# The opening of a fused decoder layer on 8 cores: another weight set in the opening loop, the variance in one pass, and modulation tiles with a lead of two

## The chip, the cores and the metric

The kernel runs on all 8 cores of one Trainium2 chip, in two dies of four. Each core computes 128 of the 1024 tokens of the output and shares nothing with the others. The metric is the device time in microseconds of the slowest core. Engines are named as in the profile: TensorE (PE, with its weight loads PEld), VectorE (DVE), ScalarE (ACT), GpSimd (POOL) and SyncE (SP), which issues most transfers.

## The reference

One decoder layer, D_MODEL 2048, 1024 tokens, all in float32:

```python
ada = c @ w_ada + b_ada;  shift, scale, gate = split(ada, 3)
h = layer_norm(x) * (1 + scale) + shift          # layer_norm without weights
fq, fk, fv, flog, sq, sk, sv, g_fox, g_swa, m_fox, m_swa = split(h @ w_in)
o_fox = forgetting_attention(fq, fk, fv, log_sigmoid(flog + b_f))   # 8 heads of 128, causal
o_swa = sliding_window_attention(sq, sk, sv, sinks)                 # 16 heads of 64, window 128
merged = sigmoid(m_fox) * ((o_fox * silu(g_fox)) @ w_br_fox) + sigmoid(m_swa) * ((o_swa * silu(g_swa)) @ w_br_swa)
out = layer_norm(ALPHA * x + gate * (merged @ w_out)) * ln_g + ln_b
```

## The kernel before

**Layout.** A core needs K and V of all 1024 tokens and everything else of its own 128 only. It gets x turned, as 16 tiles (KD) of 128 features by 1024 tokens, its own tokens last. Float32 products of full precision are made from three products of rounded halves: an operand is split into a high part (`_hi`, a cast to fp32r on ScalarE) and a low part (`_lo`, the difference, on VectorE), and TensorE adds hi x hi, hi x lo and lo x hi.

**Statistics.** x comes as 8 transfers of 1 MB, two tiles each (`x_loaded`). TensorE sums the tiles over features by products with `ones` (L1300) as they land, ScalarE copies the sums, two products spread the mean over all partitions (L1305), VectorE subtracts it from the 16 tiles (L920), ScalarE squares each (L660), TensorE sums the squares (L1311). One-column products bring the variance into [128, 8] (L1318), a few small operations make 1/std (`r8`), eight products spread it (L1325) into `stat_b`. Modulation sums of the first tiles stand between these on TensorE.

**Modulation.** `ada(k)` (L1269) makes shift and scale of tile k with 32 records of products from a 2 MB tile of `w_ada`, in one row form; ScalarE copies the row (`row_copy`, L648), `row_fold(k)` (L1290) turns it into two columns and VectorE adds the bias (L964, signal `row_mod`). The 16 weight tiles go through 4 slots (`ADA_SLOT`). Two of these, and the squares, lie where `h_hi` is later written, so the later tiles have fewer slots. ADA_LEAD is 5: in step k of TensorE's loop stand `ada(k+5)` and `row_fold(k+5)`. The first four are made ahead (`early_fold`).

**The opening loop over 16 tiles.** Per tile k: VectorE makes (x - mean) * scale / std of tile k+1 (`scaled`, L944), ScalarE adds shift and rounds it to `h_hi` (L675), VectorE makes `h_lo` of tile k (L952). The opening weights of tile k come in two chunks: A (K and V of head 0 and half of Q, 768 columns, L633 and L956) and B (the other half of Q, 512 columns, L641 and L959). VectorE's step ends with the modulation of tile k+4. TensorE's step k waits for `h_lo_ready` and the low part of A, then: K unit (6 products of 512 columns), V unit (6), three products for Q into W0, `ada(k+5)`, three for Q into SB, two for the forget gate's first half, `row_fold(k+5)`. The forget gate's second half (`forget_b`, 32 products, L1336) follows the loop.

**Behind the opening.** An order written out in `make_schedule` alternates K and V units of heads 1 to 7 (4 pieces of 24 products each) with pieces of the own-token jobs (`OWN_JOBS`), and hangs the attention steps of each head, the forget gate's 31 small steps (`fg`, during K of head 1) and the gate sums on them. Weights stream as 512 KB pairs through `w_raw`. All queues are in order; each engine waits on counting semaphores.

Of the kernel before, what the change touches and what calls it, by code (L numbers as in the profile page):

```python
# [50 lines left out]
A_COLS, B_COLS = 2 * P + HALF, HALF  # L51
START_CHUNKS = 2 * KD
# [4 lines left out]
ADA_EARLY = 4  # L57
ADA_LEAD = 5

ADA_SLOT = [k % 4 if k < 12 else (0, 1, 3, 0)[k - 12] for k in range(KD)]  # L60
# [4 lines left out]
OWN_JOBS = ["gf0", "gf1", "sq0", "sq1", "sk", "sv", "gs0", "gs1"] + [f"m{n}" for n in range(8)]  # L65
# [8 lines left out]
def make_schedule():  # L74
# [15 lines left out]
    units = [(kind, h, c) for h in range(1, FOX_HEADS) for kind in "KV" for c in range(UNIT_PIECES)]  # L90
# [8 lines left out]
    for n, (unit, width) in enumerate(zip(units, groups)):  # L99
        kind, h, c = unit  # L100
        h -= 1
        early, late = [], []
        if h == 0 and kind == "K":
            late = [("fg", i) for _ in range(8) for i in [next(fg, None)] if i is not None]
        elif kind == ("V" if h == 0 else "K"):
            early = {1: [("v_turn", h, 1)]}.get(c, [])
            late = {0: [("v_turn", h, 0)], 1: [("scores", h)], 2: [("p_turn", h), ("k_out", h + 1)] if h == 0 else [("p_turn", h)],
                    3: [("p_v", h)] if h == 0 else [("k_out", h + 1), ("p_v", h)]}[c]
        if kind == "V" and c == UNIT_PIECES - 1:
            late = late + [("v_out", h + 1)]  # L110
        put(unit)
        if 1 <= h <= 4:
            r = 2 * (4 * (kind == "V") + c)
            put(("gate", h - 1, r))
            put(("gate", h - 1, r + 1), *([("gate_out", h - 1)] if r == KD - 2 else []))
# [26 lines left out]
for _p, (_item, _tasks) in reversed(list(enumerate(SCHEDULE))):  # L142
    ALL[_p + STAGE_LATER][1].extend([("stage",) + t for t in _tasks if t[0] in ("own_out", "gate_out")])
# [7 lines left out]
STAGED = [t for _, tasks in ALL for t in tasks if t[0] in ("own_out", "gate_out")]  # L151
# [10 lines left out]
for _k in range(-START_CHUNKS, len(ITEMS) // 2):  # L162
# [36 lines left out]
def stream_arrays(w_in, w_ada, w_br_fox, w_br_swa, w_out):  # L199
# [11 lines left out]
    def own_cols(job, c):  # L211
# [6 lines left out]
        base = {"gf": C_GF + n, "sq": C_SQ, "gs": C_GS}.get(job[:2], C_MF + n)  # L218
# [17 lines left out]
    start_a = np.concatenate([win[:, :, C_FK:C_FK + P], win[:, :, C_FV:C_FV + P], win[:, :, C_FQ:C_FQ + HALF]], axis=2)  # L236
    start_b = np.ascontiguousarray(win[:, :, C_FQ + HALF:C_FQ + 2 * HALF])
# [3 lines left out]
    return main, start_a, start_b, flog, ada_tiles  # L241
# [14 lines left out]
def build(nc):  # L256
# [7 lines left out]
    w_start_a = dram_in("w_start_a", (KD, P, A_COLS))  # L264
    w_start_b = dram_in("w_start_b", (KD, P, B_COLS))
# [13 lines left out]
    with ctx:  # L279
# [12 lines left out]
        open_hi_a, open_lo_a = [[t[:, i * A_COLS:(i + 1) * A_COLS] for i in range(2)] for t in (flat_hi, flat_lo)]  # L292
        open_hi_b, open_lo_b = [t[:, 2 * A_COLS:2 * A_COLS + B_COLS] for t in (flat_hi, flat_lo)]
# [9 lines left out]
        var8 = sb("var8", [P, 8])  # L303
        std8 = sb("std8", [P, 8])
# [76 lines left out]
        with ExitStack() as s:  # L381
# [33 lines left out]
        early_rows = [work[:, 0, HALF:], work[:, 1, HALF:]]  # L415
        ada_row = [w_raw[:, i, A_COLS:] for i in range(2)]
# [5 lines left out]
        T = ctx.enter_context(nc.psum_tensor("turn_bank", [P, HALF], F32))  # L422
        y_banks = (U[:, 2, :], U[:, 3, :], W0[:])

        names = """ones_ready ident_ready mask_ready pick_ready sel_ready mean_summed part_copied mean_ready centered squared sq_summed
            var_summed var_ready std_ready r_small r_spread r_ready t_ready h_hi_ready h_lo_ready ada_summed early_copied early_folded
            early_mod row_copied row_folded row_mod flw_ready
# [78 lines left out]
        with nc.Block() as block:  # L506
# [104 lines left out]
            def _(act):  # L611
# [249 lines left out]
                for p in range(AHEAD):  # L861
                    split_hi(p)
# [759 lines left out]
```

## Time and profile before

| | us |
|---|---|
| three timed runs | 977.42, 980.08, 980.42 (median 980.08) |
| the profiled execution, its own time | 975.42 |
| its span on core 0, the slowest | 973.6 |
| spans of the 8 cores | 958.1 to 973.6 |
| TensorE busy | 857.1 (88%) |
| VectorE busy | 526.1 (54%) |
| ScalarE busy | 413.8 (42%) |
| GpSimd busy | 94.8 (10%) |
| moved by transfers | 196.09 MB, mean 201 GB/s |

The profile is of one execution, on the slowest core. A busy share is a mean over stages of different kinds, so the stages have to be read apart. The end of a matmul record is modelled. The mean granted clock of TensorE is 0.936 to 0.968 on the eight cores, where 1 is 2.4 GHz and 0.5 is 1.2 GHz.

### The profile page before, as it was taken

How to read it: one execution, taken by the hardware profiler on the slowest of the kernel's cores; microseconds unless marked ns; L12 is line 12 of the kernel's file. 1: busy time of each engine (PE TensorE's matmuls, PEld its weight loads, DVE VectorE, ACT ScalarE, POOL GpSimd, SP SyncE). 2: the span in 40 equal slices, each digit the busy share in tenths (PEclk: the TensorE clock that was granted, in tenths of full speed). 3: DMA queues.
4: the chain of work that ended last, by engine and by line, in shares of the span. 5: the costliest groups of instructions: out<-in, count | busy, mean ns of one | idle time of the engine just before them, and what ended most of it. 6: DMA issues, size and time to landing. Idle time of an engine off the chain costs nothing.

```text
span 973.6 us, 13971 instructions; the slowest of 8 cores (958.1 to 973.6 us)
## 1 busy us (share of the span) xinstructions
PE 857.1 (88%) x4300; PEld 658.1 (68%) x4300; DVE 526.1 (54%) x744; ACT 413.8 (42%) x687; POOL 94.8 (10%) x86
## 2 busy tenths in 40 slices
PE   3795898998899999999999999999996788986792
PEld 0253566776687877888887877888874676764562
DVE  0352444738545545534554644334435774787895
ACT  0251333533544333323333524444346565654771
POOL 1000000000000000000000000000012231443460
PEclk9998799999899999999999999999999887999997
DMA  8999987432345665645565664344459664799971
GB/s 229 337 323 330 297 274 255 121 121 97 113 139 160 207 198 177 205 144 167 169 209 181 194 196 151 109 141 130 134 157 322 240 207 137 215 325 306 319 276 44
DMA packets 57672, 196.09 MB, mean 201 GB/s; under 512 B 6256, under 2 KB 6904, under 8 KB 55296
## 3 DMA queue, kind: packets, MB, share of 16 engines
q1 hardware_dynamic: 50656, 181.52, 58.6%
q10 hardware_dynamic: 6880, 13.63, 4.2%
q8 instruction: 37, 0.61, 0.3%
q14 instruction: 35, 0.29, 0.1%
q0 software_dynamic: 64, 0.04, 0.0%
HBM read 188.88 MB, written 6.29 MB: 200 GB/s over the span
## 4 chain that ended last, share of the span: by engine, by line
PE 64%; DMA 13%; DVE 7%; ACT 5%; issue 5%; SPq 3%; ACTq 1%; DVEq 0%; POOL 0%; POOLq 0%
PE units L1251 33%; DMA w_raw<-w_start_b 6%; PE own_bank L1242 5%; PE own_bank L1244 5%; PE own_bank L1243 5%; DMA late_f<-w_main 5%; DMA x_raw<-x_turned 2%; PE turn_bank L1269 2%; DVE w_lo L898 2%; SPq L560 2%; PE units L1311 1%; ACT w_hi L625 1%; PE units L1242 1%; PE units L1244 1%; PE units L1243 1%
## 5 line engine op out<-in xcount | busy, mean ns | idle before, releaser
L898 DVE TENSOR_TENSOR w_lo<-w_raw,w_hi 128x512 fp32r<-128x512 f32 x247 | 169.6, 708 | 229.9 <-ACT w_hi L625 229.2
L625 ACT CAST w_hi<-w_raw 128x512 fp32r<-128x512 f32 x259 | 154.7, 621 | 235.2 <-PE units L1251 170.1
L1251 PE MATMUL units<-h_hi,w_hi 128*128 128x512 f32 x512 | 163.2, 400 | 1.1 <-DVE w_lo L956 0.7
L1251 PE MATMUL units<-h_lo,w_hi 128*128 128x512 f32 x512 | 160.8, 396 | 0.0
L1251 PE MATMUL units<-h_hi,w_lo 128*128 128x512 f32 x512 | 160.6, 395 | 0.0
L1251 PEld LDWEIGHTS units<-h_hi,w_lo 128*128 128x128 f32 x512 | 97.1, 190 | 22.0
L1251 PEld LDWEIGHTS units<-h_lo,w_hi 128*128 128x128 f32 x512 | 96.9, 189 | 21.9
L1251 PEld LDWEIGHTS units<-h_hi,w_hi 128*128 128x128 f32 x512 | 93.7, 190 | 21.4 <-issue 2.9
L1242 PE MATMUL own_bank<-w_hi,h_hi 128*128 128x512 f32 (+1 forms) x237 | 94.7, 399 | 10.3 <-DVE w_lo L898 7.1
L1243 PE MATMUL own_bank<-w_lo,h_hi 128*128 128x512 f32 (+1 forms) x237 | 91.0, 384 | 0.0
L1244 PE MATMUL own_bank<-w_hi,h_lo 128*128 128x512 f32 (+1 forms) x237 | 91.0, 384 | 0.0
L898 DVE TENSOR_TENSOR late_r<-late_f,late_r 128x512 fp32r<-128x512 f32 x58 | 53.3, 947 | 20.6 <-ACT late_r L625 19.7
L1242 PEld LDWEIGHTS own_bank<-w_hi,h_hi 128*128 128x128 f32 x237 | 45.5, 192 | 22.6 <-issue 14.3
L625 ACT CAST late_r<-late_f 128x512 fp32r<-128x512 f32 x72 | 42.0, 620 | 29.4 <-PE own_bank L1244 10.9
L1243 PEld LDWEIGHTS own_bank<-w_lo,h_hi 128*128 128x128 f32 x237 | 45.4, 192 | 9.3 <-issue 1.0
L1244 PEld LDWEIGHTS own_bank<-w_hi,h_lo 128*128 128x128 f32 x237 | 45.2, 191 | 9.5
L594 POOL MEMSET late_r<- 128x1024 f32 x1 | 1.0, 964 | 518.9 <-PE units L1251 518.9
L1079 DVE SCALAR_TENSOR_TENSOR gate_acc<-w_raw,c_sb,gate_acc 128x512 f32<-128x512 f32 x60 | 44.9, 748 | 6.8 <-DMA w_raw<-w_main 3.6
L607 POOL TENSOR_TENSOR w_lo<-late_f,w_hi 128x512 fp32r<-128x512 f32 x29 | 41.5, 1431 | 62.0 <-ACT w_hi L625 62.0
L959 DVE TENSOR_TENSOR w_lo<-w_raw,w_hi 128x512 fp32r<-128x512 f32 x16 | 11.1, 692 | 61.7 <-ACT w_hi L641 61.7
L898 DVE TENSOR_TENSOR w_lo<-late_f,w_hi 128x512 fp32r<-128x512 f32 x31 | 34.9, 1154 | 10.6 <-ACT w_hi L625 10.4
L625 ACT CAST w_hi<-late_f 128x512 fp32r<-128x512 f32 x60 | 35.1, 618 | 9.1 <-DMA late_f<-w_main 5.0
(301 smaller groups left out, 1294.4 us busy)
## 6 DMA issues: line engine op xcount, KB each, us to landing
w_raw<-w_main SPq DMA_DIRECT2D x178, 512.0 KB, 4.4
late_f<-w_main SPq DMA_DIRECT2D x66, 512.0 KB, 13.7
ada_ring<-w_ada_tiles SPq DMA_DIRECT2D x9, 2048.0 KB, 20.8
ada_more<-w_ada_tiles SPq DMA_DIRECT2D x7, 2048.0 KB, 21.6
x_raw<-x_turned SPq DMA_DIRECT2D x8, 1024.0 KB, 16.8
w_raw<-w_start_a SPq DMA_DIRECT2D x16, 384.0 KB, 7.3
staged<-staging ACTq DMA_DIRECT2D x20, 256.0 KB, 2.7
late_f<-staged ACTq DMA_DIRECT2D x18, 256.0 KB, 14.2
```

Source lines behind the costliest of these rows:

```text
L560: sp.dma_start(raw_buffers[slot], w_main[k].rearrange("p (b n) -> p b n", b=2)).then_inc(raw_loaded[slot], 16)
L607: nc.gpsimd.tensor_tensor(slot_lo[w_slot(w)], raw, slot_hi[w_slot(w)].bitcast(F32), ALU.subtract).then_inc(S["pool_lo"], 1)
L625: nc.scalar.copy(slot_hi[w_slot(w)], raw).then_inc(S["piece_hi"], 1)
L898: tt(slot_lo[w_slot(w)], raw, slot_hi[w_slot(w)].bitcast(F32), ALU.subtract).then_inc(S["piece_lo"], 1)
L959: tt(open_lo_b, raw, open_hi_b.bitcast(F32), ALU.subtract).then_inc(S["start_b_lo"], 1)
L1079: ins = stt(out=gate_acc[:], in0=raw, scalar=c_sb[:, r:r + 1], in1=gate_acc[:], op0=ALU.mult, op1=ALU.add)
L1242: mm(dst, s_hi, m_hi_, start=start, stop=False, skip_group_check=True)
L1243: mm(dst, s_hi, m_lo_, start=False, stop=False, skip_group_check=True)
L1244: return mm(dst, s_lo, m_hi_, start=False, stop=stop, skip_group_check=True)
L1251: last = mm(U[:, banks + a, :], w, h[:, k, halves[a]], start=(k == 0 and part == 0), stop=(stop and part == 2))
L1269: last = mm(bank[g:g + 32, cols], c_sb[:, r:r + 1].broadcast_to([P, 32]), ada_tile(k)[:, r, :], start=(r < 4), stop=(r >= KD - 4), skip_gr ...
L1311: last = mm(U[g:g + 32, 1, :], ones[:, 0:32], squares[:, k % (KD // 2), a * HALF:(a + 1) * HALF], start=(k < 2), stop=(k >= KD - 2), skip_ ...
```

## The change

1. The opening loop computes K of head 1 (a unit of six products over all tokens) in place of Q of the own tokens. Q becomes two own-token jobs, `fq0` and `fq1`, ahead of all others in the later order. K of head 1 is copied from its two banks to `staging` at the end of the loop. The opening weights come as 8 transfers of 768 KB, one for two tiles, in place of 16 of 384 KB and 16 of 256 KB.
2. The mean is no longer awaited. A pivot (the mean over the first 128 features of each token) is subtracted from each tile as it lands, sums of the shifted tile and of its square are made in the same pass, and the variance is the mean square less the square of the mean. The remaining mean is subtracted in a second pass, tile by tile, inside `scaled`.
3. The special path for the first four modulation tiles goes. ADA_LEAD is 2, with another table of slots, and VectorE's step ends with the modulation of tile k+2.
4. Two small loads of GpSimd move to ScalarE; attention steps of the first two heads and the gate sums move by one or two units in the order.

```diff
-ADA_EARLY = 4
-ADA_LEAD = 5
-ADA_SLOT = [k % 4 if k < 12 else (0, 1, 3, 0)[k - 12] for k in range(KD)]
+ADA_LEAD = 2
+ADA_SLOT = [k % 4 if k < 8 else (0, 1, 3, 0, 1, 0, 1, 0)[k - 8] for k in range(KD)]
-OWN_JOBS = ["gf0", "gf1", "sq0", "sq1", "sk", "sv", "gs0", "gs1"] + [f"m{n}" for n in range(8)]
+OWN_JOBS = ["fq0", "fq1", "gf0", "gf1", "sq0", "sq1", "sk", "sv", "gs0", "gs1"] + [f"m{n}" for n in range(8)]
...
 # SyncE
-                free = [((k - RAW_SLOTS) // 2 + 0.5, load_start, k) for k in range(RAW_SLOTS, START_CHUNKS)]
-                free += [(ADA_BEFORE[k] - ADA_LEAD + 0.6, load_ada, k) for k in range(4, KD)]
+                free = [(2 * (k - RAW_SLOTS) - 0.5, load_start, k) for k in range(RAW_SLOTS, OPEN_PAIRS)]
+                free += [(ADA_BEFORE[k] - ADA_LEAD + 0.3, load_ada, k) for k in range(4, KD)]
...
 # ScalarE
-                act.wait_ge(S["mean_summed"], 1)
-                nc.scalar.copy(mean_part, U[:, 0, :]).then_inc(S["part_copied"], 1)
+                act.wait_ge(S["pivot_summed"], 1)
+                nc.scalar.activation(stat_b[:], U[:, 2:4, :].rearrange("p a t -> p (a t)"), ACT.Copy, scale=1.0 / P
+                                     ).then_inc(S["pivot_ready"], 1)
                 for k in range(KD):
-                    act.wait_ge(S["centered"], k + 1)
+                    act.wait_ge(S["pivoted"], k + 1)
...
                     nc.scalar.activation(h_hi[:, k, :], work[:, k % 2, :], ACT.Identity, bias=mod[:, 0, k:k + 1]
                                          ).then_inc(S["h_hi_ready"], 1)
-                    open_split_a(k)
-                    if k + ADA_EARLY < KD:
-                        row_copy(k + ADA_EARLY)
-                    open_split_b(k)
+                    if k == 0:
+                        open_split(0)
+                    if k + 1 < KD:
+                        row_copy(k + 1)
+                    if k % 2 == 1 and k + 1 < KD:
+                        open_split((k + 1) // 2)
...
 # VectorE
-                    tt(x_raw[:, k, :], x_raw[:, k, :], mean_b, ALU.subtract).then_inc(S["centered"], 1)
+                    dve.wait_ge(x_loaded[k // 2], 16)
+                    tt(x_raw[:, k, :], x_raw[:, k, :], stat_b[:], ALU.subtract).then_inc(S["pivoted"], 1)
...
+                def modulation(q):
+                    dve.wait_ge(S["row_folded"], q + 1)
+                    c = 2 * P + 2 * (q % 2)
+                    tt(mod[:, :, q:q + 1], T[:, c:c + 2].unsqueeze(2), b_ss[:, :, q:q + 1], ALU.add
+                       ).then_inc(S["row_mod"], 1)
+                modulation(0)
...
                 def scaled(k):
-                    mod_wait(dve, k)
+                    own(tt(x_raw[:, k, :], x_raw[:, k, :], mean_b[:], ALU.subtract))
+                    dve.wait_ge(S["row_mod"], k + 1)
...
                 scaled(0)
+                modulation(1)
                 for k in range(KD):
                     if k + 1 < KD:
                         scaled(k + 1)
+                    if k == 0:
+                        open_low(0)
                     dve.wait_ge(S["h_hi_ready"], k + 1)
                     stt(out=h_lo[:, k, :], in0=work[:, k % 2, :], scalar=mod[:, 0, k:k + 1],
                         in1=h_hi[:, k, :].bitcast(F32), op0=ALU.add, op1=ALU.subtract).then_inc(S["h_lo_ready"], 1)
-                    (low parts of A and B, modulation of tile k + ADA_EARLY)
+                    if k % 2 == 1 and k + 1 < KD:
+                        open_low((k + 1) // 2)
+                    if k + 2 < KD:
+                        modulation(k + 2)
...
+                dve.wait_ge(S["open_used"], KD)
+                for i, bank in enumerate(k1_banks):
+                    nc.vector.tensor_copy(staging[:, i, :], bank).then_inc(S["k1_saved"], 1)
...
 # TensorE, in the loop over tiles
+                    unit(u_banks[0:2], hi[:, 0:P], lo[:, 0:P], k, stop)
+                    unit(u_banks[2:4], hi[:, P:2 * P], lo[:, P:2 * P], k, stop)
-                    last = products(W0[:], own_tokens(k), (hi[:, 2 * P:A_COLS], lo[:, 2 * P:A_COLS]), k == 0, stop)
-                    last.then_inc(S["open_used"], 1)
                     if k + ADA_LEAD < KD:
                         ada(k + ADA_LEAD)
-                    open_taken_wait(pe, 2 * k + 1)
-                    products(SB[:, 0, :], own_tokens(k), (open_hi_b, open_lo_b), k == 0, stop).then_inc(S["open_used"], 1)
+                    unit(k1_banks, hi[:, 2 * P:], lo[:, 2 * P:], k, stop).then_inc(S["open_used"], 1)
                     last = forget_a(k)
                     if k + ADA_LEAD < KD:
                         row_fold(k + ADA_LEAD)
```

## Rows read from the trace of the kernel before

**Rows 1.** The page's slices of the span: transfers, busy tenths in each of 40.
```profile
DMA  8999987432345665645565664344459664799971
```

**Rows 2.** Transfer issues: KB of one, median us from issue to landing.
```profile
ada_ring<-w_ada_tiles SPq DMA_DIRECT2D x9, 2048.0 KB, 20.8
...
w_raw<-w_start_a SPq DMA_DIRECT2D x16, 384.0 KB, 7.3
...
w_raw<-w_start_b SPq DMA_DIRECT2D x16, 256.0 KB, 10.7
```

**Rows 3.** Window: PE, PEld, DVE, ACT, POOL busy, granted clock, transfer share, GB/s.
```profile
80.00:100.00 20.00, 9.80 (x74) 6.55 (x76) 2.10 (x4) 2.76 (x4) 0.00 (x0) 0.76 1.01 336
```

**Rows 4.** TensorE's timeline, opening: start, length (us), line, operation, count, [idle before].
```profile
11.39 2.05 PE L1300 MATMUL units<-x_raw,ones 128*32 128x512 f32 x8 [11.39 <-DMA x_raw<-x_turned]
...
34.14 2.05 PE L1300 MATMUL units<-x_raw,ones 128*32 128x512 f32 x8 [0.85 <-DMA x_raw<-x_turned]
...
37.01 3.45 PE L1305 MATMUL units<-work,spare 128*128 128x512 f32 x4 [0.82 <-ACT work L654]
...
58.15 2.99 PE L1311 MATMUL units<-squares,ones 128*32 128x512 f32 x12
...
62.09 1.92 PE L1318 MATMUL score_banks<-spare,work 128*128 128x1 f32 x16 [0.94 <-DVE work L923]
...
76.50 0.71 PE L1251 MATMUL units<-h_hi,w_hi 128*128 128x512 f32 x2 [0.69 <-DVE w_lo L956]
```

**Rows 5.** TensorE's timeline, starts of four tiles in the loop.
```profile
105.28 0.71 PE L1251 MATMUL units<-h_hi,w_hi 128*128 128x512 f32 x2
...
112.39 0.72 PE L1251 MATMUL units<-h_hi,w_hi 128*128 128x512 f32 x2
...
182.82 0.62 PE L1251 MATMUL units<-h_hi,w_hi 128*128 128x512 f32 x2
...
187.44 0.70 PE L1251 MATMUL units<-h_hi,w_hi 128*128 128x512 f32 x2
```

**Rows 6.** TensorE's timeline, work that followed idle times.
```profile
99.09 3.64 PE L1269 MATMUL turn_bank<-ada_more,c_sb 128*32 128x256 f32 x32 [10.20 <-DVE mod L964]
...
118.26 3.43 PE L1269 MATMUL turn_bank<-ada_ring,c_sb 128*32 128x256 f32 x32 [2.16 <-DVE mod L964]
...
167.51 1.93 PE L1269 MATMUL turn_bank<-ada_more,c_sb 128*32 128x256 f32 x32 [2.50 <-DVE mod L964]
...
243.52 0.48 PE L1242 MATMUL own_bank<-w_hi,h_hi 128*128 128x512 f32 x1 [3.58 <-DVE w_lo L898]
```

**Rows 7.** The chain that ended last: the forget gate's second half.
```profile
201.63 7.40 PE turn_bank L1336 x32
```

**Rows 8.** Tile x_raw: ns min/median/max, first and last start.
```profile
L920 DVE TENSOR_TENSOR x_raw<-x_raw,units x16: 1207/1210/1222, 40.6 to 57.5; 128x1024 f32<-128x1024 f32 x16
```

**Rows 9.** SyncE's queue: the issue of the first opening weights.
```profile
22.49 2.52 SPq L520 DMA_DIRECT2D w_raw<-w_start_a  x1
```

**Rows 10.** Tile w_raw up to 24 us: from that issue to its landing.
```profile
DMA to landing us min/median/max: 38.5/38.5/38.5
```

**Rows 11.** ScalarE's timeline in the loop.
```profile
99.03 0.81 ACT L633 CAST w_hi<-w_raw 128x768 fp32r<-128x768 f32 x1
...
102.89 0.37 ACT L648 COPY w_raw<-turn_bank 128x256 f32<-128x256 f32 x1 [3.04 <-PE turn_bank L1269]
```

**Rows 12.** VectorE's timeline in the loop.
```profile
98.78 0.15 DVE L964 TENSOR_TENSOR mod<-turn_bank,b_ss 128x2 f32<-128x2 f32 x1
...
98.86 1.27 DVE L944 SCALAR_TENSOR_TENSOR work<-x_raw,mod,stat_b 128x1024 f32<-128x1024 f32 x1
...
101.25 0.95 DVE L956 TENSOR_TENSOR w_lo<-w_raw,w_hi 128x768 fp32r<-128x768 f32 x1
```

**Rows 13.** Windows, columns as in rows 3: the clock behind two idle times.
```profile
99.00:105.00 6.00, 5.91 (x39) 3.17 (x39) 3.19 (x3) 1.22 (x3) 0.00 (x0) 0.51 0.85 273
245.00:248.00 3.00, 3.00 (x8) 2.33 (x8) 1.71 (x3) 1.04 (x1) 0.00 (x0) 0.50 0.86 283
```

More of the change, by code:

```diff
@@ L149 @@
 GATE_ITEMS = [i for i in ITEMS if i[0] == "gate"]
-STAGED = [t for _, tasks in ALL for t in tasks if t[0] in ("own_out", "gate_out")]
+STAGED = [t for _, tasks in ALL for t in tasks if t[0] in ("own_out", "gate_out") and t[1] not in Q_JOBS]
 STAGE_OF = {t: n for n, t in enumerate(STAGED)}
@@ L161 @@
 RAW_SLOT, _ring = [], list(range(RAW_SLOTS))
-for _k in range(-START_CHUNKS, len(ITEMS) // 2):
+for _k in range(-OPEN_PAIRS, len(ITEMS) // 2):
     if _k == TAIL_PAIR:
@@ L1250, in unit @@
                         for a in range(2):
-                            last = mm(U[:, banks + a, :], w, h[:, k, halves[a]], start=(k == 0 and part == 0),
+                            last = mm(banks[a], w, h[:, k, halves[a]], start=(k == 0 and part == 0),
                                       stop=(stop and part == 2))
@@ L1316, in _ @@
-                pe.wait_ge(S["part_copied"], 2)
-                for b in range(8):
-                    last = mm(SB[:, 1, b:b + 1], work[:, 1, (b % 4) * P:(b % 4 + 1) * P], spare[:, (b // 4) * P:(b // 4) * P + 1],
-                              start=True, stop=True)
-                last.then_inc(S["var_summed"], 1)
-                ada(3)
+                        last = mm(U[g:g + 32, bank, :], ones[:, 0:32], src[:, a * HALF:(a + 1) * HALF],
+                                  start=(k < 2), stop=(k >= KD - 2), skip_group_check=True)
@@ new lines, in _, with spread @@
+                sq_sum(KD - 1)
+                pe.wait_ge(S["part_copied"], 2)
+                for n in range(2):
+                    for b in range(8):
+                        last = mm(SB[:, 1 - n, b:b + 1], work[:, n, (b % 4) * P:(b % 4 + 1) * P],
+                                  spare[:, (b // 4) * P:(b // 4) * P + 1], start=True, stop=True)
+                    last.then_inc(S["var_summed"], 1)
+                def spread(src, bank):
+                    for b in range(8):
+                        last = mm(U[:, bank + b // 4, (b % 4) * P:(b % 4 + 1) * P], src[:, b:b + 1].broadcast_to([P, P]),
+                                  ident[:], start=True, stop=True)
+                    return last
```

289 lines of the change are left out of this document (132 added, 157 removed).

## The prediction

> **What bounds the kernel now.** I read the page's slices first, for the place where no engine is full. In the first six slices (24.3 us each, a fortieth of the span) the transfers stand at 8 or 9 tenths, and from the eighth to the thirtieth mostly at 3 to 6 [rows 1]. So up to about 150 us the kernel waits for bytes, and afterwards for TensorE. Then the issue list, for what those bytes are: the modulation tiles are 2048 KB each (16 of them, 9 in the ring shown), and the two opening weight streams are 16 times 384 KB and 16 times 256 KB [rows 2]. A window of the opening confirms it: from 80 to 100 us the transfers are full at 336 GB/s and TensorE works for 9.8 of 20 us [rows 3].
>
> Third, TensorE's timeline of the opening, for its fixed points. The column sums of x begin at 11.39, with the first pair of tiles, and the last at 34.14, the broadcast of the mean takes 3.45 us, the sums of squares run until 61.1 (58.15 + 2.99), the eight one-column products of the variance start at 62.09, and the first units of tile 0 start at 76.50 [rows 4]. Fourth, the same timeline in the loop over tiles. Where nothing waits, the units of one tile start at 105.28 and those of the next at 112.39: 7.1 us for a tile with a modulation sum in it. Without one it is 182.82 to 187.44, 4.6 us [rows 5]. Waits between tiles end with the modulation column that VectorE adds (10.20, 2.16, 2.50 us) [rows 6], which stands behind a weight split that waited for its transfer. The 16 tiles take from 76.50 to 201.63, where the second half of the forget products begins and runs for 7.40 [rows 4, 7]; that is 125 us, against 14 x 7.1 + 2 x 4.6 = 108.6 if nothing waited and 14 tiles held a sum.
>
> **The change, part by part.** The matrix work is the same. In the opening, six 512-column products of a tile for Q become six for the second K head. Later, 32 pieces of Q (96 products) come in and 4 pieces of that K unit (96 products) go.
>
> *Bytes.* The opening loads 8 x 768 KB of weights in place of 16 x 640 KB: 6.3 MB in place of 10.5 MB [rows 2]. With the 33.6 MB of modulation tiles, 39.8 MB are left behind x, and at 336 GB/s [rows 3] they need 119 us, so they could be in at 153. The 4.2 MB (and what else Q brings, less the K unit) go to the middle of the kernel, where the transfers are at 3 to 6 tenths [rows 1], and cost nothing there; were that cover gone, 7.3 MB would cost 22 us.
>
> *The variance.* VectorE now subtracts a pivot from each tile as it lands. The pivot is there at 11.4 (the first landing, by the first sums) + 3.5 for the broadcast [rows 4] + 1.2 for ScalarE's copy, about 16. A subtraction takes 1.21 [rows 8] and a pair of tiles lands every 3.2 us ((34.14 - 11.39) / 7), so VectorE is up with x when the last pair lands at 34.1. Two subtractions later, at 36.5, the last square and its sum are left. I allow them 2.5 us of the 3.0 that the last twelve records of sums took [rows 4], so the sums are complete at about 39, where they were at 61.1. The copy brings the one-column products to 40 in place of 62.09. There are two sets of eight of them, some 2 us more. If the way from there to the first unit kept its length, 76.50 - 62.09 = 14.4 us [rows 4], the first unit would come at 56.
>
> *What is late next.* It does not come then, because the first opening weights are behind the four modulation tiles. That transfer was issued at 22.49 and landed 38.5 us later, at 61.0, and its place in the queue does not change [rows 9, 10]. ScalarE's order is now h of tile 0, split of opening pair 0, copy of modulation row 1. So row 1 waits for the pair: 61.0 + 0.82 (split) + 0.37 (row) [rows 11] + 0.5 for the fold and its signal = 62.8. VectorE stands at the modulation of tile 1, ahead of everything else in its queue: 0.15, subtraction 1.21, scaling 1.28, low part of the pair 0.95, low part of h 1.28 [rows 8, 12], with 0.1 for a signal here and there. The first unit starts at about 67.8. That is 8.7 us earlier than now, not 20.
>
> *The lead of two.* This is the term that decides. In VectorE's loop over tiles the modulation of tile k+2 is the last instruction of step k, and it waits for the fold of row k+2. The fold is the last thing that TensorE does in its step k. Behind that wait in VectorE's queue stand, in step k+1, the subtraction and scaling of tile k+2 and only then the low part of tile k+1, without which TensorE doesn't begin step k+1. So TensorE's step and three long VectorE instructions follow each other. Before, the modulation added in step k was for tile k+4 and its fold lay in TensorE's step k-1, so VectorE never stood behind the running step. The gap per tile is 0.1 (signal) + 0.15 (modulation) + 1.21 (the new second subtraction) + 0.1 + 2.5 (scaling and low part: from 98.86 to the next instruction at 101.25, which overlaps by 0.1) + 0.1 [rows 8, 12] = 4.1 us. The subtraction with all operands in SBUF has no row of its own. Its bounds are the 128x768 form, 0.95, and that form stretched by 4/3, 1.27; I take the 1.21 of the same shape with one operand in PSUM [rows 8, 12]. Open splits (every second tile) and ScalarE's row copies fall into TensorE's step and are hidden; uncovered the split would be 0.95 every second tile. There are 14 such gaps, ahead of tiles 1 to 14. Tile 15 has its low part ready.
>
> *The clock.* TensorE is idle for 4.1 us ahead of each tile. After an idle of 2.16 us the same 32 products took 3.43 us in place of 1.93, after 3.58 us the clock stood at its lower level (1.2 GHz) from 245 to 248, and after 2.50 us it did not fall [rows 6, 13]. Each of these two low stretches lasts some 3.3 us (all of that 3.43 us sum, and the three us from 245), in which half the work is lost: 1.65 us. The bounds are nothing (as after the 2.50) and 2.9 us (after the idle of 10.20 [rows 6] the low level held from 99 to 104.9 [rows 13]). The gap is nearest to the 3.58, so I take 1.6 for each of 14: 22 us. The Trainium skill ("TensorE: Matmul & The Clock Gate", section on oscillation in real kernels) says that a kernel whose every K tile ends in a wait for the next one starts each tile at the slow clock. By that rule all 14 gaps pay, 22 us; by the count of short idles that are named here (two of three) it would be 15.
>
> *The sum.* The forget products' second half starts at 67.8 + 14 x 7.1 + 2 x 4.6 + 14 x 4.1 + 22 = 256, against 201.6: 54 us later. The modulation transfers are no longer the bound: a tile of 2048 KB needs 6.2 us and a step takes 12.8, even in the late part where only two slots are left. At the end of the opening two 128x512 copies of K join VectorE's queue, each under the 0.95 of the 128x768 form, while TensorE has 7.4 us of forget products [rows 7], so they are hidden; uncovered they are under 2 us. The two small loads that GpSimd issued are now ScalarE's, between its copy of V and its first three splits. An issue takes SyncE up to 2.52 us [rows 9], so at most 5 us of the same 7.4, hidden too. Behind it the program is as long as before. The forget gate's 31 small steps now stand among groups of four own pieces instead of three, which may shorten the stall of 3.58 us [rows 6] by 1 us in all; V of the second unit may wait up to 1 us for its bank. I count -1. The span goes from 973.6 to 1027. The profiled execution took 975.4, which is 2.0 to 5.0 us under the three timed runs (median 980.1). I put 2 us of that on: 975.4 + 53 + 2 = **1030 us**.
>
> **Rivals.**
> 1. *The clock doesn't fall* in gaps of this length, because TensorE is 60% busy around them. For it: the 2.50 idle. Against it: the 2.16 and 3.58 [rows 6, 13]. The sum without 22: 1008.
> 2. *The clock falls for longer*, 5.8 us after each gap as after the long idle: 14 x 2.9 = 41 in place of 22, 1049. Against it: no idle under 4 us did that.
> 3. *It is faster.* The modulation is folded in time, VectorE's chain lies under TensorE's step, and the step runs at its own length. The forget half then starts at 67.8 + 99.4 + 9.2 = 176.4, 25 us earlier, and the kernel takes 952. It decides if the wait for the fold is over when VectorE reaches it. Against it is the order of the two queues as written. For it: the bytes would allow it (153).
> 4. *The change gives nothing and costs nothing*: the later stream, with 7.3 MB more in it, or the forget steps hand back or take tens of us such that the two cancel. I see no row for it.
>
> **How the numbers follow.** Forecast 0.68 (own range 1020 to 1040), rival 1 0.10, rival 2 0.11, rival 3 0.08, rival 4 0.03. The range reaches over rival 1 and to the middle between the forecast's end and rival 2, 1007 to 1045, and leaves out rival 3, rival 4 and half of rival 2, 0.17. Within 0.3% (3 us) is about what a measurement of this kernel can't tell from no change. Slower 0.68 + 0.10 + 0.11 = 0.89, faster 0.08, same 0.03.
>
> **What would show it.** The first unit near 68 with the split of pair 0 ended by its transfer at 61. In the loop, TensorE's step to step time 12 to 13 us for tiles 0 to 13 and 4.6 for the last two. TensorE's idle ended by the low part of h, 14 times about 4.1 us, and VectorE's idle ended by the fold. The transfers well below full from 70 us on. The granted clock at half for some 3 us in each tile. The second forget half at about 256, and from there to the end 771 us or so, as now. The prediction is wrong if VectorE's wait for the fold is short, if the first unit comes before 61, or if the stretch behind the opening changes by more than 5 us.

## The result, and the profile after

| | before | changed |
|---|---|---|
| median, us | 979.6 | 1060.1 (1057.3 to 1064.5) |
| ratio, 95% interval | 1 | 1.0816 (1.0781 to 1.0851) |
| the profiled execution: its time, span | 975.4, 973.6 | 1061.5, 1059.9 |
| second forget half starts (the core shown) | 201.6 | 269.6 |
| from there to the end | 772.0 | 790.3 |

The medians are over all timed executions, and the ratios leave out those in which the cores of one die ran clearly longer than those of the other at a lower clock.

The changed kernel is 80.5 us slower. The forecast was 1030 with a range to 1045: the direction and the main cause, two engines that wait for each other in turn, were right, but it was 30 us short. In the profiled executions the span grew by 86.3 us, 68.0 of it in the opening and 18.3 behind it.

TensorE's timeline on the slowest core after the change (core 6), answering to [rows 4] and [rows 6]: the pivot, the last sums, the one-column products, the wait for modulation row 1, the first unit, and the first units of tiles 2 and 3.

```profile
10.89 3.75 PE L1291 MATMUL units<-x_raw,ones 128*128 128x512 f32 x4 [10.89 <-DMA x_raw<-x_turned]
...
37.51 1.70 PE L1297 MATMUL units<-squares,ones 128*32 128x512 f32 x6
40.16 3.70 PE L1316 MATMUL score_banks<-spare,work 128*128 128x1 f32 x32 [0.95 <-DVE work L913]
...
61.42 0.98 PE L1283 MATMUL turn_bank<-fold,w_raw 128*128 128x1 f32 x4 [7.30 <-ACT w_raw L625]
67.68 1.19 PE L1260 MATMUL units<-h_hi,w_hi 128*128 128x512 f32 x2 [5.28 <-DVE h_lo L963]
...
94.26 1.19 PE L1260 MATMUL units<-h_hi,w_hi 128*128 128x512 f32 x2 [4.45 <-DVE h_lo L963]
...
107.90 1.19 PE L1260 MATMUL units<-h_hi,w_hi 128*128 128x512 f32 x2 [4.45 <-DVE h_lo L963]
```

The one-column products start at 40.2 (forecast 40, before 62.09), and the first unit at 67.68 (forecast 67.8). The idle of 7.30 us ahead of the fold is the wait for the row that ScalarE copies behind the split of pair 0. Then two neighbouring tiles start 13.64 us apart, where it was 7.1 [rows 5].

The chain that ended last, in the loop and at its end: start, length, what.

```profile
94.26 4.94 PE units L1260 x12
...
258.11 4.92 PE units L1260 x12
...
264.90 2.81 PE units L1260 x12
...
269.57 7.41 PE turn_bank L1341 x32
```

The twelve products that open a step take 4.9 us in tiles 2 and 14 and 2.81 in tile 15, which has no gap ahead of it. What stands in the gap is on VectorE's timeline of the same step, answering to [rows 12]:

```profile
89.92 0.16 DVE L933 TENSOR_TENSOR mod<-turn_bank,b_ss 128x2 f32<-128x2 f32 x1 [8.32 <-PE turn_bank L1283]
90.00 1.22 DVE L942 TENSOR_TENSOR x_raw<-x_raw,mean_b 128x1024 f32<-128x1024 f32 x1
91.53 1.28 DVE L947 SCALAR_TENSOR_TENSOR work<-x_raw,mod,stat_b 128x1024 f32<-128x1024 f32 x1 [0.31 <-DVE x_raw L942]
92.73 1.28 DVE L963 SCALAR_TENSOR_TENSOR h_lo<-work,mod,h_hi 128x1024 fp32r<-128x1024 f32 x1
```

VectorE waits 8.32 us for the fold, does modulation, subtraction, scaling and low part one behind the other, and TensorE starts at 94.26, 0.25 us after the last ends at 94.01. Four windows in a row show the clock (columns as in [rows 3], answering to [rows 13]): the end of TensorE's work, most of the gap, the first 4.1 us of the next step's work, and the rest of that step.

```profile
89.50:91.60 2.10, 0.32 (x3) 0.23 (x3) 1.37 (x3) 0.00 (x0) 0.00 (x0) 1.00 0.99 406
91.60:94.26 2.66, 0.00 (x0) 0.03 (x1) 2.40 (x2) 1.15 (x1) 0.00 (x0) 0.50 0.93 389
94.26:98.40 4.14, 4.14 (x10) 3.27 (x11) 0.00 (x0) 0.00 (x0) 0.00 (x0) 0.50 0.26 90
98.40:103.50 5.10, 5.05 (x48) 3.13 (x46) 0.00 (x0) 1.11 (x2) 0.00 (x0) 1.00 0.30 71
```

The clock falls to its lower level in the gap, 6.8 us in all, and 4.1 us of them lie under the step's work. The waits from 60 to 290 us (who waited for whom, us, times, longest) give the sum over the loop:

```profile
PE units L1260 <- DVE h_lo L963: 68.0, 15, 5.3
...
DVE mod L933 <- PE turn_bank L1283: 134.6, 15, 9.6
```

TensorE waits 15 times for a low part, and VectorE 15 times for a fold: each waits for the other in turn. The page's slices of the transfers, answering to [rows 1], show that in the loop they bound nothing behind 80 us (the slices are 26.5 us long, the fourth begins at 79, the eleventh ends at 291):

```profile
DMA  8994333231233334546555566666446957499981
```

The issue list has the opening weights at half the size that the change's description and the prediction give them (768 KB each, 6.3 MB together):

```profile
w_raw<-w_start SPq DMA_DIRECT2D x8, 384.0 KB, 9.4
```

They are 3.1 MB. By the prediction's own rate that leaves 36.7 MB behind x, which need 109 us in place of 119 and could be in at 143. The time that was forecast does not hang on it.

Behind the opening, three windows on core 6 show what the forecast had no term for:

```profile
277.00:327.00 50.00, 42.63 (x175) 33.02 (x174) 31.90 (x51) 20.46 (x32) 0.00 (x0) 0.95 0.31 101
327.00:477.00 150.00, 150.00 (x629) 126.89 (x630) 72.19 (x111) 59.39 (x99) 0.00 (x0) 0.81 0.44 144
477.00:777.00 300.00, 299.74 (x1449) 244.66 (x1448) 157.31 (x239) 125.19 (x207) 0.00 (x0) 1.00 0.59 189
```

For 150 us TensorE is never idle and its granted clock is 0.81 of full, neither of the two usual levels. What that costs shows on two places of TensorE's program, one ahead of the stretch and one behind it: first on core 6, then on core 5 of the same die, which stays at 1.00 there.

```profile
329.60 1.05 PE L1244 MATMUL turn_bank<-ident,scratch 128*128 128x128 f32 x4
...
490.82 1.13 PE L1476 MATMUL turn_bank<-spare,ident 8*128 8x256 f32 x4
```

```profile
331.57 1.06 PE L1244 MATMUL turn_bank<-ident,scratch 128*128 128x128 f32 x4
...
475.12 1.13 PE L1476 MATMUL turn_bank<-spare,ident 8*128 8x256 f32 x4
```

The same work takes 161.2 us on core 6 and 143.6 on core 5: 17.7 us lost.

### The profile page after: what moved, and what is told of

It reads as the page before. It is cut to its first block, busy times and chain, and to the rows that moved or that the text cites. A ratio compares the mean times of both kernels' runs of the same rounds, so it can differ in the third digit from the quotient of the medians.

```text
span 1059.9 us, 14144 instructions; the slowest of 8 cores (1031.7 to 1059.9 us)
## 1 busy us (share of the span) xinstructions
PE 902.4 (85%) x4332; PEld 700.2 (66%) x4332; DVE 548.0 (52%) x772; ACT 418.9 (40%) x693; POOL 92.8 (9%) x83
## 4 chain that ended last, share of the span: by engine, by line
PE 69%; DVE 9%; DMA 9%; issue 5%; ACT 4%; SPq 2%; ACTq 1%; DVEq 0%
PE units L1260 34%; PE own_bank L1249 6%; PE own_bank L1251 6%; PE own_bank L1250 6%; DMA late_f<-w_main 5%; DMA w_raw<-w_start 4%; PE turn_bank L1274 2%; PE units L1249 2%; DVE h_lo L963 2%; PE units L1250 2%; PE units L1251 2%; DVE x_raw L942 2%; PE own_bank L1260 1%; PE score_banks L1260 1%; DVE w_lo L888 1%
## 5 line engine op out<-in xcount | busy, mean ns | idle before, releaser
L888 DVE TENSOR_TENSOR w_lo<-w_raw,w_hi 128x512 fp32r<-128x512 f32 x281 | 191.9, 704 | 229.1 <-ACT w_hi L610 225.4
L610 ACT CAST w_hi<-w_raw 128x512 fp32r<-128x512 f32 x287 | 171.4, 621 | 226.0 <-PE units L1260 145.9
L1260 PE MATMUL units<-h_hi,w_hi 128*128 128x512 f32 x480 | 171.1, 441 | 68.0 <-DVE h_lo L963 68.0
L1260 PEld LDWEIGHTS units<-h_lo,w_hi 128*128 128x128 f32 x480 | 101.9, 212 | 24.6
L1249 PE MATMUL own_bank<-w_hi,h_hi 128*128 128x512 f32 (+1 forms) x253 | 104.8, 414 | 8.5 <-DVE w_lo L888 7.4
L1251 PE MATMUL own_bank<-w_hi,h_lo 128*128 128x512 f32 (+1 forms) x253 | 101.0, 399 | 0.0
L1250 PE MATMUL own_bank<-w_lo,h_hi 128*128 128x512 f32 (+1 forms) x253 | 101.0, 399 | 0.0
L888 DVE TENSOR_TENSOR late_r<-late_f,late_r 128x512 fp32r<-128x512 f32 x44 | 42.9, 998 | 23.3 <-ACT late_r L610 22.6
L625 ACT COPY w_raw<-turn_bank 128x256 f32<-128x256 f32 x16 | 6.0, 372 | 103.7 <-PE turn_bank L1274 103.7
L888 DVE TENSOR_TENSOR w_lo<-late_f,w_hi 128x512 fp32r<-128x512 f32 x46 | 40.9, 919 | 11.5 <-ACT w_hi L610 11.1
L652 ACT ACTIVATE h_hi<-work,mod 128x1024 fp32r<-128x1024 f32 x16 | 18.4, 1148 | 71.5 <-DVE work L947 71.5
```

The source lines that it names most:

```text
L610: nc.scalar.copy(slot_hi[w_slot(w)], raw).then_inc(S["piece_hi"], 1)
L625: nc.scalar.copy(ada_row[k % 2], T[:, 0:2 * P]).then_inc(S["row_copied"], 1)
L652: nc.scalar.activation(h_hi[:, k, :], work[:, k % 2, :], ACT.Identity, bias=mod[:, 0, k:k + 1]).then_inc(S["h_hi_ready"], 1)
L888: tt(slot_lo[w_slot(w)], raw, slot_hi[w_slot(w)].bitcast(F32), ALU.subtract).then_inc(S["piece_lo"], 1)
L1249: mm(dst, s_hi, m_hi_, start=start, stop=False, skip_group_check=True)
L1250: mm(dst, s_hi, m_lo_, start=False, stop=False, skip_group_check=True)
```

## Experiments

The runs were measured in four sets (the result above, then experiments 1 to 4, 5 to 8 and 9 to 11); the kernels of a set stand beside the same runs of the kernel before. "Second forget half" and "first unit" are medians over the eight cores; for the changed kernel they are 273.0 and 67.7, for the kernel before 200.4 and 76.7.

**1. The order of VectorE's queue alone.**

```diff
                 def scaled(k):
-                    own(tt(x_raw[:, k, :], x_raw[:, k, :], mean_b[:], ALU.subtract))
...
+                own(tt(x_raw[:, 0, :], x_raw[:, 0, :], mean_b[:], ALU.subtract))
                 scaled(0)
                 modulation(1)
                 for k in range(KD):
-                    if k + 1 < KD:
-                        scaled(k + 1)
...
-                    if k + 2 < KD:
-                        modulation(k + 2)
+                    if k + 1 < KD:
+                        own(tt(x_raw[:, k + 1, :], x_raw[:, k + 1, :], mean_b[:], ALU.subtract))
+                        if k:
+                            modulation(k + 1)
+                        scaled(k + 1)
```

> Only the order of VectorE's instructions in a step of the opening loop changes: low part of h of tile k first, then the subtraction of tile k+1, the modulation of tile k+1 and its scaling. Theory (the serial chain: VectorE waits for the fold of TensorE's running step with two long instructions for the next step behind the wait): the gaps of 4.5 us ahead of tiles 1 to 14 vanish and with them the low clock in each; a step takes 7.1 us, the first unit starts near 65, the second forget half near 175 to 180 in place of 270, and the time is 945 to 960. Rival A (the gap is VectorE's added work or a transfer, wherever it stands): a step still takes 11 us or more and the time is above 1010. Rival B (the clock falls for another reason than the gap): steps of 9 us, 975 or so.

Measured: 951.0 us, ratio 0.9703 (0.968 to 0.9725). The first unit is at 65.4 and the second forget half at 177.2. The waits from 60 to 280 us on its slowest core name the low part once, ahead of the first tile:

```profile
PE turn_bank L1284 <- ACT w_raw L625: 7.7, 1, 7.7
PE own_bank L1250 <- DVE w_lo L888: 6.3, 3, 3.6
PE units L1261 <- DVE h_lo L961: 2.6, 1, 2.6
```

A window over eleven of its steps has TensorE busy for 80.00 of 80 us at full clock:

```profile
80.00:160.00 80.00, 80.00 (x624) 54.93 (x621) 48.32 (x50) 21.20 (x29) 0.00 (x0) 1.00 0.79 262
```

So the same instructions, with the same added work and the same lead of two, cost nothing in another order. Rivals A and B fall.

**2. A lead of three, VectorE's order untouched.**

```diff
-ADA_LEAD = 2
+ADA_LEAD = 3
...
                 ada(1)
                 row_fold(1)
+                ada(2)
+                row_fold(2)
```

> The changed kernel with ADA_LEAD 3: modulation sum and fold of tile k+3 in TensorE's step k, the third ones ahead of the loop; VectorE's order untouched. Theory (serial chain): VectorE's wait is for a fold of the step before and is over when it comes there, so the result is that of the reordered kernel but for a first unit near 67.5: 948 to 962. Rival A (VectorE's added work): above 1010. Rival C (the two slots that are left late in the loop make transfers late once a step is short): the last tiles wait for transfers, 965 to 985.

Measured: 950.6 us, ratio 0.97 (0.9674 to 0.9726), first unit 67.8, second forget half 175.7. It is the same 951 by the other way of breaking the chain: it is the pair of order and lead that costs, neither alone. No tile waits for a transfer, so rival C falls too.

**3. Without the second subtraction.**

```diff
                 def scaled(k):
-                    own(tt(x_raw[:, k, :], x_raw[:, k, :], mean_b[:], ALU.subtract))
```

> The changed kernel without the second subtraction of the opening loop (the remaining mean isn't taken off, so h differs). Theory (the three long VectorE instructions stand one after another in the gap): the gap falls by one of them, from 4.5 to 3.2 us, the first unit comes some 1.3 us earlier, and the time falls by 14 x 1.3 + 1.3 = 19 us, to about 1041; the clock still falls in each step. Rival (VectorE isn't what the gap consists of): less than 5 us.

Measured: 1020.0 us, ratio 1.0406 (1.0382 to 1.043), second forget half 246.2. The gap is 3.25 us on its slowest core:

```profile
79.93 1.19 PE L1259 MATMUL units<-h_hi,w_hi 128*128 128x512 f32 x2 [3.25 <-DVE h_lo L962]
...
93.26 1.19 PE L1259 MATMUL units<-h_hi,w_hi 128*128 128x512 f32 x2 [3.25 <-DVE h_lo L962]
...
105.21 0.70 PE L1259 MATMUL units<-h_hi,w_hi 128*128 128x512 f32 x2 [3.25 <-DVE h_lo L962]
```

The gap fell by 1.2 us as expected, but the opening is 24.7 us shorter than in experiment 8 (270.9) in place of 19: with the shorter gap the clock loss shrank as well. The third line shows a tile that starts at full clock (0.70 for the pair in place of 1.19) after the same gap, but the clock falls 1.4 us later, with TensorE at work, for 3.4 us:

```profile
105.20:106.60 1.40, 1.39 (x6) 1.17 (x7) 0.62 (x1) 0.00 (x0) 0.00 (x0) 1.00 0.79 328
106.60:110.00 3.40, 3.40 (x16) 2.04 (x18) 0.00 (x0) 0.00 (x0) 0.00 (x0) 0.50 0.02 10
```

Its twelve products take 4.30 us in place of 4.94, so it pays too, only less.

**4. TensorE kept at work in the gap.**

```diff
                     if k + ADA_LEAD < KD:
                         row_fold(k + ADA_LEAD)
+                        for i in range(8):
+                            g = 64 + 32 * (i % 2)
+                            mm(SB[g:g + 32, 1, :], ones[:, 0:32], mean_b[:, 0:HALF], start=True, stop=True,
+                               skip_group_check=True)
```

> The changed kernel with eight idle-filling products (32 columns, float32, into an unused part of a bank) behind the fold of each step, some 4 us, so that TensorE works through the gap. It adds work and takes none away. Theory (each gap lets the clock fall, which costs 2.1 us of each step): the granted clock stays at 1 in the loop, a step takes 11.5 to 12 us in place of 13.6, the second forget half starts near 245, and the time falls by 20 to 30 us, to 1030 to 1040. Rival (the clock is not why the steps are long): steps of 13.6 or more, no gain. For what comes behind the opening: if the stretches at a granted clock of 0.81 come from the alternation in the opening, they go too and the time falls by some 15 us more, to about 1015 to 1025.

Measured: 1016.1 us, ratio 1.0373 (1.0343 to 1.0404), second forget half 244.2. A step takes 11.75 us, and its clock is full throughout:

```profile
82.78 0.71 PE L1260 MATMUL units<-h_hi,w_hi 128*128 128x512 f32 x2 [0.89 <-DVE h_lo L963]
...
90.02 3.63 PE L1364 MATMUL score_banks<-mean_b,ones 128*32 128x512 f32 x16
94.53 0.70 PE L1260 MATMUL units<-h_hi,w_hi 128*128 128x512 f32 x2 [0.89 <-DVE h_lo L963]
```

The chain has the twelve products of the first of these steps at 3.04 us:

```profile
82.78 3.04 PE units L1260 x12
```

```profile
82.80:94.50 11.70, 10.84 (x72) 5.78 (x72) 4.37 (x5) 1.52 (x2) 0.00 (x0) 1.00 0.49 165
```

Useless work of 3.6 us per step made the kernel faster: the opening is 26.7 us shorter than in experiment 8, though VectorE's four instructions still stand in the gap. That is the price of the low clock, measured apart from the gap. No core had the level 0.81 here, and the time agrees with the second half of the expectation (1015 to 1025). That fits the idea that the alternation brings it; experiments 7 and 8 test that.

**5. The first opening weights earlier** (on experiment 1).

```diff
-                for k in range(4):
-                    load_ada(k)
-                for k in range(RAW_SLOTS):
-                    load_start(k)
+                load_ada(0)
+                load_start(0)
+                load_ada(1)
+                load_start(1)
+                load_start(2)
+                load_ada(2)
+                load_ada(3)
@@ ScalarE @@
+                open_split(0)
                 act.wait_ge(S["var_ready"], 1)
...
-                    if k == 0:
-                        open_split(0)
@@ VectorE @@
+                open_low(0)
                 dve.wait_ge(S["r_spread"], 1)
...
                 scaled(0)
-                modulation(1)
...
-                        if k:
-                            modulation(k + 1)
+                        modulation(k + 1)
```

> On the reordered kernel: the first opening weights are issued behind the first modulation tile instead of the fourth, split ahead of the square root, and the modulation row of tile 1 is copied before any wait for them. Theory (the first unit, at 65.7 in the reordered kernel, waits for that transfer, which lands at 61, and no longer for the variance): the first unit comes at 57 to 58, 8 us earlier, the steps keep their 7.1 us since the bytes could be in by 150, and the time is 942 to 945. Rival (from there on the modulation tiles are late, because all bytes still have to pass): TensorE waits for transfers in the loop, and less than 3 us is left of the 8: 948 or more.

Measured: 944.2 us, ratio 0.9687 (0.9654 to 0.972), first unit 60.3, second forget half 172.0. The first unit came 5 us earlier, not 8. The statistics are now what it waits for, and they run slower than priced:

```profile
41.15 5.79 PE L1316 MATMUL score_banks<-spare,work 128*128 128x1 f32 x32 [0.94 <-DVE work L915]
```

The sixteen one-column products took 3.70 on core 6 of the changed kernel and take 5.79 here, because the clock falls earlier. From 40 to 44 us it was 0.98 on that core, and here, over the products, it is:

```profile
41.00:47.00 6.00, 5.85 (x36) 5.86 (x40) 0.34 (x3) 0.83 (x1) 0.00 (x0) 0.62 0.96 326
```

**6. The variance in two passes again** (on experiment 1).

```diff
...
+                for k in range(KD):                       # TensorE
+                    pe.wait_ge(x_loaded[k // 2], 16)
+                    last = part_sum(0, x_raw[:, k, :], k)
+                last.then_inc(S["two_summed"], 1)
+                pe.wait_ge(S["two_copied"], 1)
+                for a in range(2):
+                    last = mm(U[:, 2 + a, :], spare[:, a * P:(a + 1) * P], mean_part, start=True, stop=True)
+                last.then_inc(S["pivot_summed"], 1)
...
-ACT.Copy, scale=1.0 / P
+ACT.Copy, scale=1.0
```

> On the reordered kernel: the variance in two passes again (the true mean of all tiles is awaited and subtracted, then squares and sums), the rest as it is. What is left of the change is K of head 1 in place of Q and the lead of two, in the order that doesn't wait. Theory (one pass brings the sums of squares some 22 us forward, of which the wait for the first opening weights keeps 5): the first unit comes at 80 to 84 in place of 65.7 and the time is 951 + 16 = 967. Rival (the transfers or the rest of the opening hide the variance): 955 or less.

Measured: 971.4 us, ratio 0.9948 (0.9928 to 0.9968), first unit 85.6, second forget half 197.8. The first unit is 1.6 us later than the upper end of what was expected. In the order that doesn't wait, one pass is therefore worth 20.2 us of the first unit against this run, and some 2.5% of the time (0.9948 to 0.9703, from two sets). Not all of it is a gain over the kernel before: two passes cost more here than there, since this run sums the shifted tiles again beside their squares, has two sets of one-column products and keeps the second subtraction, and its first unit is 9 us later than before (76.7). Over the kernel before, the first unit gains 11.3 us in experiment 1. The other half of the gain lies in the loop: from the first unit to the second forget half it takes 112.2 us here and 111.8 in experiment 1, against 123.7 before. With the later first unit, the rest of the change is half a per cent faster than before.

**7. One instruction more in the gap.**

```diff
                     own(tt(x_raw[:, k, :], x_raw[:, k, :], mean_b[:], ALU.subtract))
+                    own(tt(x_raw[:, k, :], x_raw[:, k, :], x_raw[:, k, :], ALU.min))
```

> The changed kernel with one more VectorE instruction of 128x1024 (the minimum of x with itself) behind the subtraction in each step. Theory (everything behind VectorE's wait adds to the gap, one for one): the gap goes from 4.5 to 5.8 us, the second forget half comes 15 x 1.3 = 19 us later at the same clock loss, and the time is about 1080; stretches at a granted clock of 0.81 stay, as the alternation does. Rival (the clock loss isn't fixed per step but grows with the gap): more than 30 us.

Measured: 1072.2 us, ratio 1.0976 (1.094 to 1.1012), second forget half 295.5. The gap is 5.78 us:

```profile
84.46 1.19 PE L1261 MATMUL units<-h_hi,w_hi 128*128 128x512 f32 x2 [5.78 <-DVE h_lo L964]
...
100.07 1.19 PE L1261 MATMUL units<-h_hi,w_hi 128*128 128x512 f32 x2 [5.78 <-DVE h_lo L964]
```

Against the changed kernel of the same set (experiment 8, 270.9) the opening is 24.6 us longer, 5 more than the 19 of the instruction, so the loss to the clock grows with the gap, though by less than the rival's bound. The twelve products take some 4.8 and 5.46 us in turn from step to step. And although idle and full load alternate more strongly here than anywhere, no core shows 0.81 in the profiled execution.

**8. The changed kernel once more.**

> The changed kernel once more, to see on how many cores and where the granted clock of 0.81 comes again. If the alternation of idle and full load in the opening brings it, it is again on several cores, from late in the loop until 100 us or more behind it, and the time is 1055 to 1065. If it was chance of one execution, few cores have it and the time is about 1040.

Measured: 1045.2 us, ratio 1.0712 (1.0677 to 1.0747), second forget half 270.9, as in the first profile. No core shows the clock of 0.81. The same three windows as above, on its slowest core:

```profile
277.00:327.00 50.00, 45.61 (x187) 34.60 (x185) 31.87 (x51) 17.59 (x27) 0.00 (x0) 0.97 0.36 114
327.00:477.00 150.00, 147.03 (x688) 119.87 (x688) 79.36 (x121) 66.30 (x110) 0.00 (x0) 0.99 0.52 165
477.00:777.00 300.00, 299.74 (x1452) 244.65 (x1452) 156.23 (x237) 124.98 (x207) 0.00 (x0) 1.00 0.59 185
```

In the middle window TensorE finishes 688 products in place of 629, and the stretch from the second forget half to the end is 769.8 us (272.58 to 1042.4) in place of 790.3. The kernel is the same, so the 20 us are no part of what the change always costs. The alternation alone does not bring them: it is here too, and stronger in experiment 7, without the level.

**9 to 11. Changed, reordered and experiment 5 on one chip.** The kernels are those of experiments 8, 1 and 5, unchanged.

> The changed kernel a third time, in one call with the next two so that all three stand beside the same runs of the kernel before. So far its ratio was 1.082 with granted clocks of 0.81 on six cores behind the opening, and 1.071 without any. If those stretches belong to the chip and the execution, the opening is again 70 us longer (second forget half at 270 to 273) and the ratio 1.07 to 1.085, by how many cores have them.

> The reordered kernel again, on the same chip as the changed one. Theory (serial chain): 9 to 10% under the changed kernel and 3% under the kernel before, as in the first call: a ratio of 0.968 to 0.972.

> The kernel with the first opening weights fetched earlier again. Its first unit came 5 us earlier than the reordered one's (median of the cores), so on one chip it should be 4 to 6 us faster than it: a ratio of 0.963 to 0.966. If the later steps give it back, the two agree within 1 us.

Measured: 1046.3 us, ratio 1.0707 (1.0643 to 1.0771); 952.0 us, 0.9729 (0.968 to 0.9778); 945.7 us, 0.9661 (0.9606 to 0.9716). The second forget half is at 271.9, 178.2 and 171.3. Experiment 5 beats both given kernels, and the reordered one by 6 to 7 us, a little more than expected. The intervals of these last two overlap; the shift of 6.9 us in the profiles agrees with it.

## Why the forecast was short, step by step

Two terms of the sum failed, and a third was a little short. The clock in the gaps was priced at 22 us and cost 27 to 31. The stretch behind the opening was taken as it was, 771 us, and took 790.3 on the slowest core of the first profile, at a clock level that the sum has no term for; the prediction itself names a change of more than 5 us there as a sign that it is wrong. The gaps came out 4.9 us longer.

**The first unit** at 67.8: measured 67.68, by the steps given (row 1 behind the transfer that lands at 61, then five VectorE instructions).

**The chain of order and lead**: right, shown by experiments 1 and 2, each of which breaks it and brings 951. It is 14 gaps in the loop, plus the one ahead of the first tile.

**The length of a gap** (4.1 us) was under-sized: 4.45. The second subtraction is 1.22 as priced. The two handovers were taken at 0.1 each; from the end of the subtraction to the scaling it is 0.31 and from the low part to TensorE 0.25. 14 x 0.35 = 4.9 us.

**The clock** (22 us) was the mis-sized term of the opening. I priced 14 low stretches of 3.3 us. There are 15 (tile 0 has an idle of 5.28 us ahead of it too), and on core 6 TensorE works through 3.4 to 4.2 us of each at the lower level: 12 products take 4.6 to 4.95 us where those of tile 15 take 2.81, 31 us together. Against the 3.04 of experiment 4, which also follow a wait, it is 27, and experiment 4 gained 26.7. The stretch of 3.3 us came from rows in which the clock fell only when TensorE was at work again, for 3.4 us:

```profile
243.50:244.80 1.30, 1.28 (x6) 1.00 (x7) 1.30 (x3) 0.00 (x0) 0.00 (x0) 1.00 0.38 60
244.80:248.20 3.40, 3.40 (x10) 2.64 (x9) 2.11 (x3) 1.04 (x1) 0.00 (x0) 0.50 0.80 264
```

In most steps of the changed kernel it falls within the gap and stays low for 6.8 us, of which 4.1 lie under work. The sum with measured terms is 67.7 + 14 x 7.1 + 2 x 4.6 + 14 x 4.45 + 15 x 2.1 = 270.1, and 269.6 was measured on core 6. In place of a fixed price per gap the loss depends on the gap. From the slowest core of each run, with step = (second forget half - first unit - 9.3) / 14 and loss = step - 7.1 - gap:

| | gap | step | loss |
|---|---|---|---|
| order changed (1) | none | 7.4 | 0.3 |
| filled gap (4) | 4.45 | 12.0 | 0.4 |
| no second subtraction (3) | 3.25 | 12.3 | 1.9 |
| changed (core 6, first profile) | 4.45 | 13.8 | 2.2 |
| one instruction more (7) | 5.78 | 15.4 | 2.6 |

(The steps are means and take in the slower first tile, so they lie some 0.2 above those shown; experiment 1, with no gap at all, shows 0.3 by this reckoning. For experiment 4 the gap is that of the changed kernel, of which 3.6 us are filled.) The rule that the forecast took from the Trainium skill ("TensorE: Matmul & The Clock Gate", on oscillation), that each K tile starts cold when a wait ends every tile, holds for the tiles shown of the changed kernel. In experiment 3 one tile of the three shown starts at full clock, and the clock falls 1.4 us into it. Every gap paid, as the 22 us assume, and the price per tile was too low.

**Behind the opening** (771 us): this is the other missed term. Core 6 took 790.3, and the cores without the level 0.81 took 764 and 768 in the same execution. The forecast had no term for it. The kernel before had that level too: on its cores 6 and 7 for 147 us between 50 and 211, where their second forget half came at 206 and 205, that of the other six at 197 to 202, and on cores 2 and 3 for 50 and 63 us from 897 on. Its slowest core, 0, had none of it. On cores 0 to 3 of the changed kernel it began at 208 to 210, still in the loop.

Of the 32.9 us by which core 6 (1059.9) is above the forecast span (1027), 13.8 are in the opening (269.6 against 255.8) and 19.1 behind it. The timed executions of that set agree: in all four, the cores with a mean clock of 0.909 or more take at most 1044.7 us, and the slowest is always one at 0.891 or less and takes 1055.6 to 1062.9. In experiments 8 and 9 the level was absent, the ratio was 1.071, and the time 1045 to 1046, which is 68 to 70 us over the kernel before in the same sets, where 50 were forecast. So in time 12 to 15 of the 30 us missed are the level 0.81, and the rest are the gaps and the clock within them. Without the level the measured time would have lain at the upper end of the range; that it showed on the slowest core of all four executions is nothing that the rows of the kernel before could tell.

**The bytes and the variance**: the bytes did stop being the bound, with the transfers at 1 to 4 tenths in the loop. One pass does bring the one-column products 22 us forward (62.09 to 40.16). Both gains are real, as experiments 1 and 6 show: the first unit is 11.3 us earlier and the loop 11.9 us shorter than before. The changed kernel keeps 9 us of the first and loses the second and more to waiting.

**The range** (1007 to 1045) ended between the forecast and rival 2, and rival 2 (a loss of 2.9 us per gap, 1049) is the nearest of the cases: the loss was 1.8 to 2.1, between the two.

**Left open**: what brings the clock of 0.81, on which cores, and when. In the profiled executions it stood on four cores of the kernel before for 50 to 147 us, on six of the changed kernel for 126 to 156 us, on two for 40 to 46 us in experiments 1, 2 and 3, and on none in experiments 4 to 11. The changed kernel took 1057 us or more in all four timed runs of the first set and 1050 or less in all six of the later sets, two of them on one chip and four on another; whether the change makes the level more likely is not shown.

## What to carry to other kernels

In an in-order queue, what counts is what stands behind a wait. When a lead is shortened, compare for each engine the step in which the awaited result is made with the step that the engine is in; if the two are the same step, the engines take turns instead of overlapping. The cure may be the order of three instructions, without touching lead, bytes or work. And a short idle of TensorE that recurs in every step should be priced with its clock: here 4.45 us of waiting cost some 6.5.

## What the runs showed of the hardware

- Useless products in an idle time can pay: experiment 4 adds 3.6 us of work to each of 14 steps and makes the opening 27 us shorter.
- The loss to the clock grows with the idle in front of it, from 1.9 us per step at 3.25 us to 2.6 at 5.78. It is not one fixed stretch: the low clock lasts 3.4 us in most steps of experiment 3 and 6.8 in those of the changed kernel.
- There is a third granted level, 0.81, for up to 156 us in a profiled execution. It costs less than its share of the clock: the stretch above takes 17.7 us longer on core 6 than on core 5, where some 152 us at 0.81 would cost 29 if all time scaled with the clock. Products of 512 columns start 0.26 us apart at 0.81 and 0.23 at 1.00.
- The Trainium skill ("TensorE: Matmul & The Clock Gate", Part 1, the warning on the peak-current limiter) tells of a die going to 13/16 of the clock, 0.81, once three of its cores run dense products, for as long as the load lasts. The level agrees; the extent doesn't. All eight cores of the changed kernel run dense products from 280 to 700 us (98% busy or more), and most of that is at 1.00. The four cores of one die had the level together until 361 us, and of the other die two had it until 483 us and two not at all.
